# Roots and reciprocals of the norms on two other engines, and another order at the seams

**Profiler page.** One profiled execution on the slowest core, in us unless ns is written; L12 is line 12 of the kernel. 1 busy time (PEld: TensorE's weight loads), 2 busy tenths in 40 slices (PEclk: granted clock), 3 DMA queues, 4 the chain that ended last, 5 costly groups with the idle time before them and its releaser, 6 DMA issues.

```text
span 938.2 us, 12996 instructions
## 1 busy us (share of the span) xinstructions
PE 898.0 (96%) x5152; PEld 771.7 (82%) x5152; DVE 745.9 (80%) x1054; ACT 492.9 (53%) x680; POOL 77.7 (8%) x154
## 2 busy tenths in 40 slices
PE   5999989999999999989999999899999899999996
PEld 4898778888888898878888888678877788888885
DVE  5688758889787799988989887689888888675566
ACT  5786555445445554455445445466465554454451
POOL 5000020000010100011000010020000101000001
PEclk9999999999999999999999999999999999999999
DMA  5565729988885497538888885156653786556421
GB/s 212 195 250 189 271 107 371 349 297 323 318 311 204 157 383 270 216 142 343 319 322 321 332 310 206 67 202 217 205 207 142 297 334 242 191 192 239 180 90 46
DMA packets 33548, 224.44 MB, mean 239 GB/s; under 512 B 4224, under 2 KB 4752, under 8 KB 7504
## 3 DMA queue, kind: packets, MB, share of 16 engines
q1 hardware_dynamic: 22208, 155.33, 44.1%
q0 software_dynamic: 10960, 67.92, 20.1%
q10 hardware_dynamic: 320, 0.37, 0.1%
HBM read 222.54 MB, written 1.06 MB: 238 GB/s over the span
## 4 chain that ended last, share of the span: by engine, by line
PE 70%; DVE 15%; ACT 6%; issue 5%; DMA 2%; POOL 1%; SPq 0%; DVEq 0%; ACTq 0%; POOLq 0%
PE ps L396 24%; PE ps L426 20%; PE ps L395 10%; DVE lo L1250 3%; PE ps L463 3%; DVE landing L1327 2%; DMA landing<-in_weights 2%; PE ps L443 2%; ACT hi L814 2%; PE ps L412 2%; PE ps L507 2%; PE ps L398 1%; DVE work L1303 1%; PE ps L523 1%; DVE lo L1259 1%
## 5 line engine op out<-in xcount | busy, mean ns | idle before, releaser
L1250 DVE TENSOR_TENSOR lo<-landing,hi 128x2048 fp32r<-128x2048 f32 x135 | 306.3, 2285 | 38.5 <-ACT hi L814 38.4
L396 PE MATMUL ps<-xs_a,hi 128*128 128x512 f32 x816 | 282.4, 396 | 1.4 <-DVE lo L1250 1.4
L814 ACT ACTIVATE hi<-landing 128x2048 fp32r<-128x2048 f32 x135 | 254.8, 1907 | 19.3 <-DMA landing<-in_weights 19.3
L395 PE MATMUL ps<-xs_a,lo 128*128 128x256 f32 x714 | 199.1, 279 | 0.0
L396 PEld LDWEIGHTS ps<-xs_a,hi 128*128 128x128 f32 x816 | 147.5, 188 | 30.7 <-issue 2.5
L395 PEld LDWEIGHTS ps<-xs_a,lo 128*128 128x128 f32 x714 | 134.6, 189 | 4.6
L1327 DVE SCALAR_TENSOR_TENSOR landing<-landing,work 128x1024 f32<-128x1024 f32 x112 | 132.3, 1219 | 5.2 <-DMA landing<-in_ada 5.2
L396 PE MATMUL ps<-xs_b,hi 128*128 128x512 f32 x368 | 127.6, 396 | 0.0
L426 PE MATMUL ps<-hi,xs_b 128*128 128x512 f32 x416 | 116.2, 390 | 1.3 <-DVE work L1471 1.3
L426 PEld LDWEIGHTS ps<-hi,xs_b 128*128 128x128 f32 x416 | 77.7, 188 | 17.8 <-DVE work L1471 1.9
L395 PE MATMUL ps<-xs_b,lo 128*128 128x256 f32 x322 | 89.8, 279 | 0.0
(11 more groups left out here) (279 smaller groups left out, 1314.5 us busy)
## 6 DMA issues: line engine op xcount, KB each, us to landing
landing<-in_weights SPq DMA_DIRECT2D x146, 1024.0 KB, 6.0
landing<-in_ada POOLq DMA_DIRECT2D x56, 1024.0 KB, 5.4
work<-gate_rows POOLq DMA_DIRECT2D x4, 512.0 KB, 4.2
work<-in_ln_g POOLq DMA_DIRECT2D x4, 512.0 KB, 4.9
work<-in_ln_b POOLq DMA_DIRECT2D x4, 512.0 KB, 7.1
x_res<-in_x SPq DMA_DIRECT2D x2, 512.0 KB, 4.8
work<-in_moba_bias POOLq DMA_DIRECT2D x1, 1024.0 KB, 9.9
out<-x_res SPq DMA_DIRECT2D x4, 256.0 KB, 2.1
```

Source lines behind the costliest of these rows:

```text
L395: pe.matmul(out[:, 0:S], lo[:, h, w], xs[:, k, 0, :], start=False, stop=False)
L396: last = pe.matmul(out, hi[:, h, w], xs[:, k, :, :].rearrange("p a n -> p (a n)"), start=(k == 0), stop=(k == KB - 1))
L814: act.activation(c.hi[:, n % NHL, :], c.raw[:, place, :], ACT.Copy).then_inc(sig("w_hi"), 1)
L1250: dve.tensor_tensor(c.lo[:, h, :], c.raw[:, place, :], c.hi[:, h, :].bitcast(F32), ALU.subtract).then_inc(sig("w_lo"), 1)
```

**Starting point.**

| | busy us | share of the span |
|---|---|---|
| TensorE matmul | 898.0 | 96% |
| VectorE | 745.9 | 80% |
| ScalarE | 492.9 | 53% |
| GpSimd | 77.7 | 8% |

**Task.**

```python
def rms_norm(x, g):
    return x * rsqrt(mean(x * x) + 1e-6) * g

def first_block(x, ...):
    h = rms_norm(x, pre_mix_norm)
    x = x + rms_norm(hybrid_mixer(h, ...) @ w_out, post_mix_norm)      # LRU, GLA and MoBA branches
    h = rms_norm(x, pre_ffn_norm)
    return x + rms_norm((silu(h @ w_gate) * (h @ w_up)) @ w_down, post_ffn_norm)

def layer_norm(x, g, b):
    mu = mean(x); var = mean((x - mu) ** 2)
    return (x - mu) * rsqrt(var + 1e-5) * g + b

def second_block(x, c, ...):                # l = 0: short convolution, l = 1: forgetting attention
    for l in range(2):
        sh1, sc1, g1, sh2, sc2, g2 = split(silu(c) @ w_ada[l] + b_ada[l], 6)
        y = mixer_l(modulate(x, sh1, sc1), ...)
        x = layer_norm(sqrt(2) * x + g1 * y, ln1_g[l], ln1_b[l])
        y = swiglu(modulate(x, sh2, sc2), ...)
        x = layer_norm(sqrt(2) * x + g2 * y, ln2_g[l], ln2_b[l])
    return x
```

**Modification.** The roots leave GpSimd. ScalarE takes the square root of (second half of the squares + first half), with the first half, to which VectorE has added eps, as the bias of the activation; VectorE then makes the reciprocal. In a LayerNorm the mean's correction is folded into the same operands. Small activations (`table`) with Silu or Sqrt on one column are put ahead of the feed-forwards and the norms. At the start, the squares of x's first block are halved between VectorE and ScalarE, and the mixer's takes come ahead of the first slot's high part. Slots and modulation work are reordered behind the second feed-forward and in the feed-forwards.

```diff
@@ -222,9 +222,9 @@
         constants = sb("constants", [P, 3])
-        self.pow_half, self.col_32, self.ln_eps = (constants[:, n:n + 1] for n in range(3))
+        self.one_col, self.rms_eps, self.unused = (constants[:, n:n + 1] for n in range(3))
         self.gate_cols, self.gate_turned = self.gla_mask[:, 0:32], self.gla_mask[:, 32:64]
-        self.norm_cols = sb("norm_cols", [P, NT, 10])
+        self.norm_cols = sb("norm_cols", [P, NT, 9])
         self.soft, self.soft2 = sb("soft", [P, 16]), sb("soft2", [P, 10])
@@ -320,7 +320,7 @@
-SEAM_SLOTS = ("up0.0", "gate0.1", "v0", "b0", "up1.0", "gate1.1", "fv0", "fv1", "fv2", "up2.0", "gate2.1")
+SEAM_SLOTS = ("up0.0", "gate0.1", "v0", "b0", "up1.0", "gate1.1", "fv0", "fv1", "fv2", "fv3", "up2.0", "gate2.1")
 LAST_SLOTS = ("w_out768", "down0.10", "conv_out3", "down1.10", "fo3", "down2.10")
@@ -806,6 +806,10 @@
+    def table(function):
+
+        step(act.activation(c.unused, c.one_col, function))
+
     def high(n):
@@ -910,25 +914,42 @@
-    def rms_squares(tb, held, name):
+    def rms_squares(tb, block, held, name):
+
         act.wait_ge(sig("side_done"), side_count(name, tb))
...
         square(c.scr[tb][:, 512:D], c.side_out(tb, 1), c.stats[:, 8 + tb:9 + tb]).then_inc(sig("out_squared"), 1)
+        act.wait_ge(sig("out_squared"), 2 * block + 2)
+        act.wait_ge(sig("out_eps"), block + 1)
+        act.activation(c.stats[:, 2 + tb:3 + tb], c.stats[:, 8 + tb:9 + tb], ACT.Sqrt, bias=c.stats[:, tb:tb + 1]).then_inc(sig("root"), 1)
...
         act.wait_ge(sig("x_side"), added)
-        square(c.scr[tb][:, 0:512], c.x_res[:, tb, 0:512], c.stats[:, 4 + tb:5 + tb])
+        square(c.scr[tb][:, 0:512], c.x_res[:, tb, 0:512], c.stats[:, 4 + tb:5 + tb]).then_inc(sig("x_squared"), 1)
         act.wait_ge(sig("x_added"), added)
         square(c.scr[tb][:, 512:D], c.x_res[:, tb, 512:D], c.stats[:, 10 + tb:11 + tb]).then_inc(sig("squares"), 1)
-
-    def ln_squares(stage, tb):
-
-        t0, t1, nm0, nm, apart, less, sq0, sq1, r, shift = c.norm_pieces(tb)
+        act.wait_ge(sig("squares"), added)
+        act.wait_ge(sig("x_eps"), added)
+        act.activation(c.stats[:, 6 + tb:7 + tb], c.stats[:, 10 + tb:11 + tb], ACT.Sqrt, bias=c.stats[:, 4 + tb:5 + tb]).then_inc(sig("root"), 1)
+
+    def ln_square0(stage, tb):
+
+        t0, t1, nm0, nm, apart, less, sq0, sq1, r = c.norm_pieces(tb)
         act.wait_ge(sig("ln_mean"), 2 * stage + tb + 1)
-        square(c.side_out(tb, 0), c.scr[tb][:, 0:512], sq0, bias=nm0)
+        square(c.side_out(tb, 0), c.scr[tb][:, 0:512], sq0, bias=nm0).then_inc(sig("ln_squared"), 1)
+
+    def ln_square1(stage, tb):
+        t0, t1, nm0, nm, apart, less, sq0, sq1, r = c.norm_pieces(tb)
         act.wait_ge(sig("ln_added"), 2 * stage + tb + 1)
         square(c.side_out(tb, 1), c.scr[tb][:, 512:D], sq1, bias=nm0).then_inc(sig("squares"), 1)
+        act.wait_ge(sig("squares"), 2 + 2 * stage + tb + 1)
+        act.wait_ge(sig("ln_less"), 2 * stage + tb + 1)
+        act.activation(r, less, ACT.Sqrt, scale=-1.0, bias=sq1).then_inc(sig("root"), 1)
+
+    def ln_squares(stage, tb):
+        ln_square0(stage, tb)
+        ln_square1(stage, tb)
@@ -953,15 +974,16 @@
+        table(ACT.Silu)
         high(at[f"up{n}.1"])
...
         up_low(0)
-        high(at[f"gate{n}.2"])
         hidden_high(0)
         gate_low(1)
+        high(at[f"gate{n}.2"])
         silu(1)
@@ -994,22 +1016,31 @@
                 high_side("fv0", side)
+        table(ACT.Sqrt)
...
     act.dma_start(c.gate_w2, t["gla_gate_w2"][0]).then_inc(sig("gate_landed"), 16)
+    act.wait_ge(sig("constants"), 3)
+    table(ACT.Sqrt)
     narrow_high(0)
+    act.wait_ge(sig("x_landed0"), 16)
+    square(c.scr[0][:, 512:D], c.x_res[:, 0, 512:D], c.stats[:, 10:11]).then_inc(sig("x_half"), 1)
+    act.wait_ge(sig("x_half"), 1)
+    act.wait_ge(sig("x_half_eps"), 1)
+    act.activation(c.stats[:, 6:7], c.stats[:, 10:11], ACT.Sqrt, bias=c.stats[:, 4:5]).then_inc(sig("root"), 1)
+    act.wait_ge(sig("x_landed1"), 16)
+    step(square(c.scr[1], c.x_res[:, 1, :], c.stats[:, 5:6]))
+    act.activation(c.stats[:, 7:8], c.stats[:, 5:6], ACT.Sqrt, bias=c.rms_eps).then_inc(sig("root"), 1)
     act.wait_ge(sig("cols_landed"), 16)
+    take(MIX, 0)
+    high(at["gqk"])
+    take(MIX, 1)
+    high(at["lru_x"])
+    f_low16("g_lr", 4, 0)
     lam = c.columns("lru_lambda", 0, 2)
...
     act.activation(c.sv[0], c.sv[0], ACT.Exp, scale=-1.0).then_inc(sig("lam_exp"), 1)
-    act.wait_ge(sig("x_landed1"), 16)
-    act.activation(c.scr[1], c.x_res[:, 1, :], ACT.Square, scale=1.0 / 32, accum_out=c.stats[:, 5:6]).then_inc(sig("x_squares1"), 1)
-    high(at["gqk"])
-    take(MIX, 0)
-    take(MIX, 1)
-    high(at["lru_x"])
-    f_low16("g_lr", 4, 0)
     high(at["gv"])
@@ -1081,9 +1112,9 @@
     copy_out("mq1", c.mq[:, 2:4, :], DH ** -0.5)
+    copy_probs(c.probs_t, 0)
     act.wait_ge(sig("gla_y"), 1)
     split_high(c.xs_b, 2, c.oo)
-    copy_probs(c.probs_t, 0)
     weighed_high(c.xs_b, 4, 0)
@@ -1095,25 +1126,26 @@
     high(at["gate0.0"])
-    rms_squares(0, 1, "w_out768")
+    table(ACT.Sqrt)
+    rms_squares(0, 0, 1, "w_out768")
     high_side("up0.0", 0)
...
     take(FFN0, 0)
-    rms_squares(1, 1, "w_out768")
+    rms_squares(1, 1, 1, "w_out768")
     normed_squares(1, 2)
...
-    rms_squares(0, 2, "down0.10")
+    rms_squares(0, 2, 2, "down0.10")
     high_side("v0", 0)
...
     take(CONV, 0)
-    rms_squares(1, 2, "down0.10")
+    rms_squares(1, 3, 2, "down0.10")
     high_side("b0", 1)
@@ -1141,12 +1173,14 @@
     high_side("fv1", 1)
-    high_side("fv2", 0)
     act.wait_ge(sig("folded"), 3)
     take(FOXKV, 0)
+    high_side("fv2", 0)
     high_side("fv2", 1)
-    ln_squares(1, 1)
-    high(at["fv3"])
+    ln_square0(1, 1)
+    high_side("fv3", 0)
+    ln_square1(1, 1)
+    high_side("fv3", 1)
     take(FOXKV, 1)
@@ -1346,15 +1381,22 @@
             made = dve.tensor_tensor(c.scr[tb][:, part], c.side_out(tb, side), gain[:, part], ALU.mult)
+            if side == 0:
+                first = c.stats[:, tb:tb + 1]
+                dve.tensor_scalar(first, first, RMS_EPS, None, ALU.add).then_inc(sig("out_eps"), 1)
         mark(made)
-        dve.wait_ge(sig("rstd"), rstd)
-        settle()
+        dve.wait_ge(sig("root"), rstd)
+        step(dve.reciprocal(c.stats[:, 2 + tb:3 + tb], c.stats[:, 2 + tb:3 + tb]))
         for part, signal in zip(sides, ("x_side", "x_added")):
...
     def pre_norm(tb, rstd):
-        dve.wait_ge(sig("rstd"), rstd)
+        first, r = c.stats[:, 4 + tb:5 + tb], c.stats[:, 6 + tb:7 + tb]
+        dve.wait_ge(sig("x_squared"), tb + 1)
+        dve.tensor_scalar(first, first, RMS_EPS, None, ALU.add).then_inc(sig("x_eps"), 1)
+        dve.wait_ge(sig("root"), rstd)
+        step(dve.reciprocal(r, r))
         dve.tensor_scalar(c.scr[tb], c.x_res[:, tb, :], c.stats[:, 6 + tb:7 + tb], None, ALU.mult).then_inc(sig("normed"), 1)
@@ -1376,28 +1418,29 @@
-        t0, t1, nm0, nm, apart, less, sq0, sq1, r, shift = c.norm_pieces(tb)
+        t0, t1, nm0, nm, apart, less, sq0, sq1, r = c.norm_pieces(tb)
         if tb == 0:
...
         ln_side(tb, 1, t1).then_inc(sig("ln_added"), 1)
+        dve.wait_ge(sig("ln_squared"), 2 * stage + tb + 1)
+        mark(dve.tensor_scalar(sq0, sq0, LN_EPS, None, ALU.add))
         dve.wait_ge(sig("ln_added"), 2 * stage + tb + 1)
         dve.wait_ge(sig("ln_mean"), 2 * stage + tb + 1)
-        step(dve.tensor_scalar(nm, t0, t1, -1.0 / (32 * D), ALU.add, ALU.mult))
-        step(dve.scalar_tensor_tensor(apart, nm, nm0, c.col_32, ALU.subtract, ALU.mult))
-        dve.scalar_tensor_tensor(less, apart, apart, c.ln_eps, ALU.mult, ALU.subtract).then_inc(sig("ln_less"), 1)
+        step(dve.tensor_scalar(apart, t0, t1, 1.0 / D, ALU.subtract, ALU.mult))
+        dve.scalar_tensor_tensor(less, apart, apart, sq0, ALU.mult, ALU.subtract).then_inc(sig("ln_less"), 1)
+        mark(dve.tensor_scalar(nm, t0, t1, -1.0 / D, ALU.add, ALU.mult))
...
     def ln_scale(stage, tb, rstd):
-        t0, t1, nm0, nm, apart, less, sq0, sq1, r, shift = c.norm_pieces(tb)
-        dve.wait_ge(sig("rstd"), rstd)
-        dve.wait_ge(sig("ln_less"), 2 * stage + tb + 1)
-        step(dve.scalar_tensor_tensor(shift, nm, 32.0, r, ALU.mult, ALU.mult))
-        dve.tensor_scalar(c.scr[tb], c.scr[tb], r, shift, ALU.mult, ALU.add).then_inc(sig("normed"), 1)
+        t0, t1, nm0, nm, apart, less, sq0, sq1, r = c.norm_pieces(tb)
+        dve.wait_ge(sig("root"), rstd)
+        step(dve.reciprocal(r, r))
+        dve.tensor_scalar(c.scr[tb], c.scr[tb], nm, r, ALU.add, ALU.mult).then_inc(sig("normed"), 1)
@@ -1490,12 +1533,11 @@
         up_sum(0)
-        low(at[f"gate{n}.2"])
         hidden(0)
         hidden_low(0)
-        next_ada()
         gate_sum(1)
         next_ada()
+        low(at[f"gate{n}.2"])
         up_sum(1)
@@ -1503,6 +1545,8 @@
             low(at[f"down{n}.{turn_ - 1}"])
+            if turn_ == 2:
+                next_ada()
             gate_sum(turn_)
```

(100 more changed lines are left out.)

**Forecast.** It took TensorE as the bound, busy 898.0 of 938.2 us, so only its idle time could be won. Terms 1.0 + 1.8 + 0.8 + 3.0 + 0.8 + 0.6 = 8.0 us gave 932.5 us, between 928 and 937.5.

**Effect.** Faster: a run takes 1.4% less time than it did.

The changed kernel takes 926.77 us (median of four runs, 924.91 to 929.0), against 940.23 us for the kernel before (four runs, 939.9 to 941.31). The ratio is 0.9859, with a 95% interval from 0.9843 to 0.9875. The profiled execution has a span of 924.7 us, 13.5 us shorter too.

A forecast was written before the change was run, and what follows sets the result against it.

The forecast's parts named there:

- Only idle time of TensorE can be won, some 40 us: Whole kernel: TensorE is busy 898.0 of 938.2 us, so at most about 40 us, at start, seams and end.
- A root saves 0.5 to 0.6 us: Each norm root on the path: 1.1 us on GpSimd; ScalarE Sqrt and VectorE reciprocal take about 0.2 us each.
- All root terms with the start are 5.0 us of the sum: Start 1.0, mixer's seam 1.8, conv and attention seams 0.8 each, end 0.6 us.
- Behind the mixer 1.8 us was counted: Mixer's seam: both roots of a block are in series; 1.8 us won with the second block.
- behind the convolution it gave 0.4 for 0.8: Conv seam: two roots on the path, one hidden by a VectorE split; 0.8 us won.
- behind the attention 0.8 as forecast: Attention seam: two roots on the path, one hidden by a VectorE split; 0.8 us won.
- at the end 1.0 for 0.6: Kernel's end: GpSimd takes 1.43 and 0.57 us, but VectorE's 1.30 us product runs beside them; only 0.6 us won.
- The start was sized at 1.0 us: Kernel's start: about 1 us won from the shorter square (1.23 us halved) and the root.
- The order behind the second feed-forward gives back 3.0 us of 5.0: Behind the second feed-forward: loads of 4.89 and 4.81 us on the chain; 3 of 5.0 us TensorE idle time back.
- The feed-forward turns are filled by matmuls, so that the change does little there: Feed-forward turns between the seams: matmuls fill them, so the change does little; no gain counted.
- The tables cost nothing on the path: Table loads of 1.28 us each, a few more than before, fall where ScalarE waits; the first Silu's leaves the path.
- The rival: Square or Copy is not in the Sqrt table: Sixteen roots each bring about one more 1.28 us load onto the path; about 950 us; slower given 0.04.

**Why the direction was right and the size too small.**

**The main cause.** The change makes the kernel 13.5 us faster (940.23 to 926.77 us), and most of that is order: VectorE's and ScalarE's work was moved so that TensorE waits less. With the roots by Sqrt and reciprocal, the tables ahead and the new start, but every other order as before, the kernel took 935.68 us where the kernel before took 939.58: 3.7 to 3.9 us. The reordering gave the rest. Behind the second feed-forward it gave 3.9 to 4.4 us when done alone (935.15 us against 939.58). With only the old order at the mixer's end put back, the changed kernel was 4.3 us slower by the ratios, with only the old order at the start of the feed-forwards 4.3 us as well; in their traces, 2.3 and 3.1 us of these are the orders' own. One swap late in the feed-forwards takes away about 2.0 us. The ratios added (0.0039 for the roots, 0.0042, 0.0046 and 0.0046 for the orders, less 0.0021) make 0.0152 of the time, 14.3 us, for the 13.3 us that the changed kernel's own ratio of 0.9859 gives; so the parts account for the whole within their intervals.

**The prediction, step by step.** It forecast 932.5 us, between 928 and 937.5, by a sum of eight microseconds: 5.0 for the roots and the start, 3.0 for the order behind the second feed-forward, and nothing for any other moved line.

- *Only idle time of TensorE can be won, some 40 us.* Right. TensorE's busy time fell by only 3.9 us (898.0 to 894.1), of which the half-clock stretches are a part.
- *A root saves 0.5 to 0.6 us.* Right where it was read, behind the mixer. From the squares' total to the scaling it took 1.09 us before and takes 0.56 us now: 0.29 us of Sqrt, 0.16 us of reciprocal, and hops. The Trainium skill, "ScalarE: Activation LUTs", section "What ACT_TABLE_LOAD costs", gives 186 ns for an activation beside its elements, and some 93 ns for each operand that is a column; by that a Sqrt of one column with a column as bias takes an estimated 0.28 us, and the trace agrees with 0.29 us.
- *All root terms with the start are 5.0 us of the sum.* Too high: with them alone the kernel was 3.7 to 3.9 us faster. Behind the mixer 1.8 us was counted and the trace gave 0.6 and 0.3 for the two blocks; behind the convolution it gave 0.4 for 0.8, behind the attention 0.8 as forecast, at the end 1.0 for 0.6. The start was sized at 1.0 us and gave 0.1 us by the 19th microsecond: the first turns came 0.9 us earlier, but the first slot's high part is made later, and lru_x started at about the same time.
- *The order behind the second feed-forward gives back 3.0 us of 5.0.* The mechanism was right: two loads of 4.89 and 4.81 us left the chain, because VectorE frees their landing places earlier. The term was undersized; done alone it measured 3.9 to 4.4 us. Two things were not counted: TensorE's single wait there (4.3 us) went whole, and the half clock that followed it shrank from 6.8 to 3.4 us.
- *The feed-forward turns are filled by matmuls, so that the change does little there.* This is the step that failed most. It holds in the middle turns: the lead stays within 0.1 us from 153 to 285 us. But in the kernel before TensorE waited for VectorE at the first down product of each feed-forward, 2.0 us in three waits, and these are gone in the changed kernel:

```profile
PE ps L426 <- DVE work L1471: 2.0, 3, 1.0
```

With the old order put back, VectorE stood 1.23 us for a high part and then split a whole slot (2.29 us) ahead of the first hidden product. With the split behind it the product came 3.4 us earlier. The old order cost 3.1 us in the trace and 4.3 us in the timings. The prediction saw only a table load leave the path here, without a term of its own; with the tables not loaded ahead, the first down product was no later.
- *The reorderings at the mixer's end.* The prediction had no term for them, and this failed in the same way. Yet the waits before named both, 1.1 us for the copied probabilities and 0.8 us, the longer of two, for a low part at w_out768:

```profile
PE ps L443 <- DVE lo L1250: 1.5, 2, 0.8
PE ps L523 <- ACT work L894: 1.1, 1, 1.1
```

Together they are worth 2.3 us of the matmuls' lead in the trace; put back they cost 4.3 us in the timings, 1.5 us of it in that trace by the clock.
- *The late swap.* It had no term either, and it costs. Splitting the last gate slot ahead of the modulation work saves TensorE 1.4 us of waiting, but VectorE then stands 1.11 us for the high part, the last hidden products come late, and TensorE waits 3.3 us instead. With the swap undone the kernel took 924.09 us at a ratio of 0.9838, against 0.9859.
- *The tables cost nothing on the path.* Right where they stand. Left to be loaded at first use they made the kernel slower by 2.9 us by the ratios, and in the trace 2.1 us were lost at the start, where one load stood behind the first DMA and another in the first root, 0.7 us behind the second feed-forward and 1.3 us behind the attention. The load takes 1.28 us; behind the mixer it began 0.02 us after the activation ahead of it had ended, and the next activation started 1.30 us after it began (136.48 to 137.78 us). The Trainium skill, "ScalarE: Activation LUTs", section "What ACT_TABLE_LOAD costs", says that a switch costs 1283 ns of load and about 1380 ns of drain; the trace agrees with the load, and a drain of that length doesn't show in it.
- *The rival: Square or Copy is not in the Sqrt table.* It did not happen. The nine small activations brought nine loads, and none of the 30 squares brought one:

```profile
L811 ACT ACT_TABLE_LOAD x9 | 11.5, 1283 | 2.3 <-issue 2.1
```

**The clock.** Of the 13.5 us in the two traces, about 2.5 us is TensorE's clock. In the kernel before it fell to half (1.2 GHz) for 3.4 us behind the mixer and for 6.8 us behind the second feed-forward; in the changed kernel for 3.4 us at the end of the second feed-forward. (In both it fell once more after the last matmul, where it cost nothing.) Matmul for matmul these were worth 1.3 and 2.8 us for the change and 1.6 us against it. First the kernel before, then the changed one:

```profile
603.00:616.00 13.00, 8.65 (x27) 6.54 (x25) 8.18 (x18) 6.13 (x14) 1.83 (x1) 0.74 0.38 141
```

```profile
583.00:592.00 9.00, 7.05 (x25) 5.34 (x23) 7.47 (x11) 4.77 (x7) 0.00 (x0) 0.81 0.18 56
```

A TensorE wait of 4.3 us stood ahead of the first, one of 2.0 us ahead of the second. The Trainium skill, "TensorE: Matmul & The Clock Gate", Part 1, says that the clock follows how busy the array has recently been, and the trace agrees in that each fall came behind such a wait. It isn't certain in one execution, though. The changed kernel and its five variants have the same wait of 1.98 us behind the mixer; behind it the clock fell in three of the six traces and stayed full in three. So the 1.3 us there look like chance, while the 2.8 us stood behind the wait of 4.3 us that the new order removed. The prediction had no term for either. The changed kernel's four runs show the same spread: 924.91 us at a mean granted clock of 0.999, 925.97 at 0.996, 927.57 at 0.995 and 929.0 at 0.992.

**What stays open.** How much of the 4.3 us for each reordering is its own wait is known only from single traces (2.3 and 3.1 us there). Runs at the same mean clock of 0.995 bear this out in part: the changed kernel took 927.57 us, two runs with the mixer's orders put back 929.67 and 930.21, three with the old order at the start of the feed-forwards 931.3 to 932.09; but these are few, and on different chips. The new start and the moved folds were not tried by themselves, and all orders together were not tried without the new roots.

**What to carry to other kernels.**

Where several engines feed TensorE from fixed programs, read the order of each feeding engine against what TensorE needs next: every wait in TensorE's list, also the small ones of 1 us, names an instruction that could stand earlier, and together these were worth more here than the faster root. Ahead of a critical product put only work whose inputs are already there; a split that must wait for another engine's high part belongs behind it, and work that is always ready belongs in the gap. Where a diff has a headline and several moved lines, give each moved line a term of its own.

**What the runs showed of the hardware that had not been expected.**

On one column, a power on GpSimd took 0.56 to 0.57 us in all places of the kernel before. The addition ahead of it took 0.23 to 0.42 us in most, but 0.62 us once at the start, 1.42 us twice at the end and 2.25 us behind the second feed-forward. In the last three cases it ended 0.08 to 0.17 us after the VectorE instructions that ran beside it. Behind the second feed-forward these were two splits, which ended at 616.25 us, and the addition ended at 616.42:

```profile
613.90 2.35 DVE L1259 TENSOR_TENSOR lo<-landing,hi 128x1024 fp32r<-128x1024 f32 x2
...
614.17 2.25 POOL L1903 TENSOR_SCALAR norm_cols<-norm_cols 128x1 f32<-128x1 f32 x1 [15.57 <-ACT ps L904]
```

Beside other VectorE instructions, as the one of 0.69 us at 119.58 us, it took 0.31 us, so which ones hold it up stays open. The Sqrt on ScalarE took 0.29 us and the reciprocal 0.15 to 0.17 us each time.

After a TensorE wait of 1.98 us behind the mixer the clock fell to half for 3.4 us in three executions (granted clock 0.81 over 9 us) and not in three others (1.00), with 29 against 39 matmuls started in the same 9 us; one such stretch cost 1.3 to 1.6 us.
